# Differential attention on one core: the difference of two softmaxes taken on the products' outputs

## The edit

For a differential unit the two rows of exponentials are no longer combined before they are transposed. Both rows are transposed (twice as many blocks), ACT copies both to `PTb`, and both are multiplied by the values, into columns 0 to 127 and 128 to 255 of the unit's bank. ACT still copies the first product to `ob`. A new DVE step, `difference(s - 5)`, placed between the round and `normal(s - 1)` of step s, adds factor * second product, read from PSUM, to it. The operation on the rows of exponentials (L3480) is gone; the reciprocal and the factor stay. The signal `u_nrm` of a differential unit now comes from `difference`. Transposes of differential units wait for the exponentials alone, and `pv(u)` waits for the difference of unit u - 2 in place of ACT's copy of its output.

```diff
@@ attn_pe @@
         def tr(u):
             i, h, diff = UNITS[u]
-            pe.wait_ge(*(u_nrm if diff else u_exp).val((l, u)))
+            pe.wait_ge(*u_exp.val((l, u)))
...
-            for c in range(1 if diff else 2):
+            for c in range(2):
                 for j in range(i + 1):
...
             if diff and u >= 2:
-                pe.wait_ge(*u_out.val((l, u - 2)))
+                pe.wait_ge(*u_nrm.val((l, u - 2)))
...
             if diff:
-                for j in range(i + 1):
-                    m = pe.matmul(ps[6 + u % 2][:, 0:128], PTb[:, u % 4, 0, j * 128:(j + 1) * 128], vt[:, j, 512 + 128 * h:640 + 128 * h],
-                                  start=(j == 0), stop=(j == i))
+                for c in range(2):
+                    for j in range(i + 1):
+                        m = pe.matmul(ps[6 + u % 2][:, 128 * c:128 * c + 128], PTb[:, u % 4, c, j * 128:(j + 1) * 128],
+                                      vt[:, j, 512 + 128 * h:640 + 128 * h], start=(j == 0), stop=(j == i))
@@ attn_dve @@
-                v.wait_ge(*V.val())
-                v.scalar_tensor_tensor(out=p0, in0=p1, scalar=s_[:, 6:7], in1=p0, op0=ALU.mult, op1=ALU.add).then_inc(*u_nrm.inc((l, u)))
...
+        def difference(u):
+            i, h, diff = UNITS[u]
+            o = ob[:, i, 128 * h:128 * h + 128]
+            v.wait_ge(*u_out.val((l, u)))
+            v.scalar_tensor_tensor(out=o, in0=ps[6 + u % 2][:, 128:256], scalar=stt_[:, u % 4, 6:7], in1=o, op0=ALU.mult,
+                                   op1=ALU.add).then_inc(*u_nrm.inc((l, u)))
...
             at += REST[s]
+            if 5 <= s < 21:
+                difference(s - 5)
             if 1 <= s < 33:
                 normal(s - 1)
```

More of the change, by code:

```diff
@@ L2976, in _program @@
     u_exp = Signal(sem("unit_exp"), UL)
-    u_nrm = Signal(sem("unit_norm"), UL)
+    u_nrm = Signal(sem("unit_norm"), [(l, u) for l in range(2) for s in range(33) for u in (s - 5, s - 1) if 0 <= u < 16 and u == s - 5 or u >= 16 and u == s - 1])
     u_tr = Signal(sem("unit_T"), UL)
@@ L3357, in pv @@
             if diff and u >= 2:
-                pe.wait_ge(*u_out.val((l, u - 2)))
+                pe.wait_ge(*u_nrm.val((l, u - 2)))
             if not diff and h == 0:
-                pe.wait_ge(*(u_out.val((l, 14 + i)) if i < 2 else q_y.val((l, i - 2))))
+                pe.wait_ge(*(u_nrm.val((l, 14 + i)) if i < 2 else q_y.val((l, i - 2))))
             if diff:
-                for j in range(i + 1):
-                    m = pe.matmul(ps[6 + u % 2][:, 0:128], PTb[:, u % 4, 0, j * 128:(j + 1) * 128], vt[:, j, 512 + 128 * h:640 + 128 * h],
-                                  start=(j == 0), stop=(j == i))
+                for c in range(2):
+                    for j in range(i + 1):
+                        m = pe.matmul(ps[6 + u % 2][:, 128 * c:128 * c + 128], PTb[:, u % 4, c, j * 128:(j + 1) * 128],
+                                      vt[:, j, 512 + 128 * h:640 + 128 * h], start=(j == 0), stop=(j == i))
             else:
@@ L3484, in attn_dve @@
         n0 = first_of[l, "out"]
+        def difference(u):
[4 more added lines that the diff above has]
+                                   op1=ALU.add).then_inc(*u_nrm.inc((l, u)))
         def squares(i):
-            v.wait_ge(*u_out.val((l, 4 * i + 3)))
+            v.wait_ge(*u_nrm.val((l, 4 * i + 3)))
             v.wait_ge(*V.val())
```

## The program it belongs to

```python
def diff_mixer(q, k, v, lam, lam_init, g_subln):
    ...
        logits = jnp.einsum('bqhcd,bshcd->bchqs', qb, k,
                            preferred_element_type=jnp.float32) * scale
        logits = jnp.where(admissible[None, None, None], logits, -jnp.inf)
        p = jax.nn.softmax(logits, axis=-1)
        attn = p[:, 0] - lam * p[:, 1]
        return jnp.einsum('bhqs,bshe->bqhe', attn.astype(v.dtype), v)
    ...
    return rms_norm(out, g_subln) * (1.0 - lam_init)
```

## Baseline

| | before |
|---|---|
| median of 3 runs | 2996.53 us (2991.65 to 2999.09) |
| the profiled execution, time | 2998.16 us |
| its span, first to last instruction | 2996.0 us |
| mean granted TensorE clock | 0.958 of 2.4 GHz |
| PE, DVE, ACT busy | 93%, 59%, 38% |

### One profiled run, no edit

The page is one execution under the profiler, slowest core; times in us unless marked ns, Lnnn a source line. Parts: engine busy times, 40 slices in busy tenths (PEclk is TensorE's granted clock), DMA queues, the critical chain, the costliest instruction groups (busy, mean ns, idle before and its releaser), DMA issues.

```text
span 2996.0 us, 41851 instructions
## 1 busy us (share of the span) xinstructions
PE 2791.6 (93%) x16898; PEld 2135.4 (71%) x16898; DVE 1764.9 (59%) x3210; ACT 1136.5 (38%) x2004; POOL 151.2 (5%) x139
## 2 busy tenths in 40 slices
PE   7998877888999999999988998999999997999998
PEld 4887765776666766666645765888888774888887
DVE  4257866665777777767647698433333599443333
ACT  3322233222145555656532336432223336432222
POOL 0000000000012222222210000000000000000000
PEclk9998887889999999999999998999999998999999
DMA  6210001423359889999877230222313330222412
GB/s 227 85 57 22 1 1 45 118 60 117 134 207 346 341 342 343 357 364 342 332 281 273 99 106 1 85 92 93 120 60 120 108 115 12 85 71 78 141 53 74
DMA packets 186541, 442.37 MB, mean 148 GB/s; under 512 B 21283, under 2 KB 110694, under 8 KB 167014
## 3 DMA queue, kind: packets, MB, share of 16 engines
q1 hardware_dynamic: 161862, 396.59, 36.9%
q0 software_dynamic: 18720, 33.60, 2.9%
q10 hardware_dynamic: 5760, 9.44, 0.9%
HBM read 426.43 MB, written 38.29 MB: 155 GB/s over the span
## 4 chain that ended last, share of the span: by engine, by line
PE 68%; DVE 8%; DMA 5%; ACT 2%; issue 2%; POOL 0%; ACTq 0%; SPq 0%; POOLq 0%; DVEq 0%
PE ps L296 15%; PE ps L298 15%; PE ps L297 15%; PE ps L2496 6%; DMA hg<-h_rows,idx 2%; PE ps L2012 2%; DMA ring<-in_ew 2%; PE ps L1504 2%; PE ps L2522 2%; DVE Pb L3463 1%; PE ps L2735 1%; PE ps L2216 1%; PE ps L3368 1%; DVE bi L3267 1%; DMA yr<-y_rows 1%
## 5 line engine op out<-in xcount | busy, mean ns | idle before, releaser
L2945 DVE TENSOR_TENSOR wf<-ring,wf 128x1024 fp32r<-128x1024 f32 (+1 forms) x152 | 181.7, 1196 | 312.2 <-ACT wf L2941 311.9
L2941 ACT ACTIVATE wf<-ring 128x1024 fp32r<-128x1024 f32 (+1 forms) x152 | 156.8, 1033 | 345.1 <-PE ps L298 345.1
L296 PE MATMUL ps<-hxh,wf 128*128 128x512 f32 (+1 forms) x736 | 279.9, 380 | 2.3 <-DVE hxl L3096 2.3
L297 PE MATMUL ps<-hxl,wf 128*128 128x512 f32 (+1 forms) x736 | 279.5, 380 | 0.0
L298 PE MATMUL ps<-hxh,wf 128*128 128x512 f32 (+1 forms) x736 | 279.5, 380 | 0.0
L2434 DVE TENSOR_TENSOR spA<-ring,spA 128x1024 fp32r<-128x1024 f32 x156 | 184.6, 1221 | 106.2 <-ACT spA L2429 106.2
L2496 PE MATMUL ps<-ring,hdT 128*128 128x512 f32 x520 | 235.8, 596 | 0.8 <-issue 0.8
L2429 ACT ACTIVATE spA<-ring 128x1024 fp32r<-128x1024 f32 x156 | 157.9, 1054 | 50.6 <-DMA ring<-in_ew 41.6
L2434 DVE TENSOR_TENSOR spB<-ring,spB 128x1024 fp32r<-128x1024 f32 x104 | 124.0, 1220 | 68.6 <-ACT spB L2429 68.6
L2496 PEld LDWEIGHTS ps<-ring,hdT 128*128 128x128 f32 x520 | 94.3, 191 | 94.9 <-issue 91.9
L296 PEld LDWEIGHTS ps<-hxh,wf 128*128 128x128 f32 x736 | 138.4, 188 | 29.1 <-DVE hxl L3096 2.7
(11 more groups left out here) (617 smaller groups left out, 6187.1 us busy)
## 6 DMA issues: line engine op xcount, KB each, us to landing
ring<-in_ew SPq DMA_DIRECT2D x65, 2048.0 KB, 12.0
ring<-in_ew SPq DMA_DIRECT2D x65, 1024.0 KB
ring<-in_w_in SPq DMA_DIRECT2D x17, 2048.0 KB, 7.9
ring<-in_w_gate SPq DMA_DIRECT2D x20, 1024.0 KB, 5.5
ring<-in_w_up SPq DMA_DIRECT2D x20, 1024.0 KB, 8.0
ring<-in_w_down SPq DMA_DIRECT2D x16, 1024.0 KB, 5.0
adaw<-in_ada_w SPq DMA_DIRECT2D x24, 512.0 KB, 6.4
ring<-in_w_out SPq DMA_DIRECT2D x6, 2048.0 KB, 9.1
```

The lines of the kernel that those rows point to most:

```text
L296: pe.matmul(o, lhs[0], rhs[0], start=start, stop=False)
L297: pe.matmul(o, lhs[0], rhs[1], start=False, stop=False)
L2941: act.activation(item_part(n)[0], item_raw(n), ACT.Copy).then_inc(*w_hi.inc(n))
L2945: v.tensor_tensor(item_part(n)[1], item_raw(n), f(item_part(n)[0]), ALU.subtract).then_inc(*w_lo.inc(n))
```

## On the chip

New time over old: 1.0026, so close to no change.

| | before | after |
|---|---|---|
| median of 22 runs each | 2993.20 us (2985.30 to 3001.86) | 3000.12 us (2992.20 to 3010.15) |
| ratio, after to before | | 1.0026, 95% interval 1.0016 to 1.0035 |
| profiled execution, time (span) | 2998.16 us (2996.0) | 3009.22 us (3007.1) |
| attention stage, layer 0 / layer 1 | 98.8 / 100.4 us | 107.2 / 102.2 us |

The change costs 0.26% (0.16 to 0.35%), about 7 us. The stage is counted here from the end of the last rotated query row (the start of the memset that follows L3310) to the first instruction of the output projection (L296). The two stages together went from 199.2 to 209.4 us, +10.2 us of the +11.1 us of the profiled spans. That is more than the 6.9 us between the medians, and lies inside their interval (4.8 to 10.5 us).

A forecast was written before the change was run, and what follows sets the result against it. VectorE was taken to bound the differential half, with TensorE becoming the bound from unit 8. Per layer 2.1 - 1.0 + 1.9 = +3.0 us, two layers +6 us on the 2996.5 median: 3002.5 us, range 2991 to 3013.

The forecast's parts named there:

- VectorE's own costs: Differential half: combinations save 7.5 us, waits for the factor 1.8, differences add 4.3; VectorE's work falls 5.0 us per layer.
- ScalarE at nothing: Sixteen more copies per layer on ScalarE, at most 0.6 us each, were costed at nothing.
- TensorE's tally: Scores of unit 8 to those of unit 21: 35.4 us of TensorE work against 33.3 us of time, 2.1 short.
- The lead of 1.0 us at unit 8: Up to unit 8 VectorE still bounds and its shorter steps gain about 1.0 us per layer, subtracted from the cost.
- The wait of `pv(u)` for the difference: Product of unit u waits for the difference of unit u - 2; not in the sum, 1 us per layer in rival 1.
- rival 1: TensorE bounds earlier and dearer: 6.3 us per layer, +13 us, 3009; decides from about 4.5 us per layer; chance 0.26.
- The low clock, 1.9 us at unit 8: If TensorE's clock rises as late as before, its gaps no longer hide it around unit 8: 1.9 us per layer added.
- rival 4: An even exchange: the clock rises before unit 8, +1.1 us per layer and less, 2998.5 us; chance 0.10.
- The signs that it named: Differential half: TensorE nearly fully busy from step 8, VectorE with gaps, transposes' wait gone; separate signs would show rivals.
- rival 2: The clock stays low or falls again: about 4 us per layer above the forecast, +14 us, 3010.5; chance 0.09.
- It stays to the end of the stage: The +3.0 us per layer persists to the stage's end, since VectorE is full from step 20 to 24.
- Rival 3: VectorE stays the bound in the differential half and the change gains 5.0 us per layer, 2986.5 us; chance 0.13.

The follow-up runs named there:

- e3: Changed kernel, with the difference reading ob instead of the PSUM bank, so products no longer wait for it (result incomplete): 2992.30 us, ratio 0.9994.
- e1: Kernel before, without the combination of the two rows of exponentials (L3480), so the second softmax is missing: 2978.24 us, ratio 0.9949.
- e2: Kernel before, with both rows of a differential unit transposed and copied, the second copy unused: 2999.45 us, ratio 1.0019.
- e5: Changed kernel, with the difference of unit s - 5 moved ahead of the round in VectorE's step s, result complete: 2996.88 us, ratio 1.0020.
- e7: Kernel before, with the combination (L3480) moved from VectorE to GpSimd as two operations, result complete: 2996.77 us, ratio 1.0015.
- e6: e5 with the second row's product cut to its first block of 128 keys (result incomplete): 2989.12 us, ratio 0.9990.
- e9: Kernel before, with the combination on GpSimd for 12 of 16 units, units 8, 10, 12 and 14 left on VectorE: 2999.87 us, ratio 1.0034.

## Looking back

### Why the prediction was right, and where its steps were off

The forecast was +6 us and 3002.5, "within 0.3%"; measured are +6.9 us, 3000.12, ratio 1.0026 (the forecast started from the 2996.5 of 3 runs, and 22 runs have 2993.2). The sign holds, the size by the medians does, and the bound did pass over to TensorE. But the sum left out what cost most, the wait for the difference, and part of the agreement is luck: without that wait (e3) the cost is gone. By its steps:

- *VectorE bounds the differential half.* Shown by e1: 8.7 us less per layer without 16 operations.
- *VectorE's own costs.* The difference was taken at 0.27 us to the next start; in the profile it lasts 0.34 us and the next operation starts 0.26 us after it (2497.84 to 2498.10). L3478 now takes 0.14 us to the next start, as taken. Through the differential half of layer 1 VectorE's busy time fell from 48.96 to 45.59 us, by 3.4 where 5.0 was worked out from slots; this counts durations, which overlap, and not slots.
- *ScalarE at nothing.* e2 carries all the added copies, and the added transposes, at +0.8 to 0.9 us of the first stretch per layer. Nearly right.
- *TensorE's tally.* 35.4 us were worked out for the scores of unit 8 to those of unit 21. It took 36.6 us in both layers of e3, where nothing held it (2484.18 to 2520.75 in layer 1), and 37.0 in layer 1 of the changed kernel (2502.17 to 2539.21), but 38.9 in its layer 0. As a tally of work it is right to 3 or 4%; an instruction of the 128-column products takes 0.112 us where 0.108 was taken from the plain ones. The chain of waits of the changed kernel shows one step of it, 1.06 + 0.81 + 1.34 us, with no other engine in it:

```profile
2515.77 1.06 PE ps L3341 x4
2516.83 0.81 PE ps L3351 x6
2517.64 1.34 PE ps L3364 x12
2518.98 1.06 PE ps L3341 x4
```

- *The lead of 1.0 us at unit 8.* The sum starts at TensorE's scores of unit 8. In the changed kernel they come 0.7 us later than before (17.3 against 16.6 us into the stage), in e3 2.2 us earlier (14.4). So the term had two errors. VectorE gains more than was worked out: the differences start only at step 5, so steps 1 to 4 lose a combination of 0.27 us each with nothing in its place, which makes 4 x 0.38 + 3 x 0.24 = 2.2 us. And the wait took 2.9 us of it.
- *The wait of `pv(u)` for the difference.* The forecast's sum had it at nothing; only rival 1 had 1 us for it. This is the step that failed. The prediction looked at what stands in front of the difference for VectorE's sake, and not at what TensorE's product would stand behind: VectorE's scores and a round of 1.4 us. TensorE waited 2.5 and 2.8 us for it, and e3 puts the wait with all that it draws after it at 5.1 and 3.4 us per layer in the first stretch. e5 puts the place behind the round at 3.6 and 1.8 us of that. The rest stays with the wait even ahead of the round.
- *The low clock, 1.9 us at unit 8.* In layer 0 it came as forecast in size and place: the clock was at 0.50 up to 21.6 us into the stage, 4.3 us past the scores of unit 8, and units 8 to 21 took 2.3 us more than in e3. In layer 1 it didn't: the clock was up at 17.1, and they took 0.4 us more. In both layers the clock had first risen at about 11 and 10 us, 9 to 10 us earlier than before, and fallen again. In e3 it rose at 10.4 and 8.7 us and stayed up through the differential half.
- *The sum.* Up to the scores of unit 21 the changed kernel is 6.1 and 4.5 us behind before, where +3.0 was forecast; e3 is 1.0 and 1.1 us behind, which is the +1.1 of rival 4. The two stages cost 10.2 us in both pairs of profiles, where 6 was forecast.
- *The signs that it named.* TensorE is busy near the whole of the windows, VectorE has gaps, and the transposes no longer wait for it: as named. But TensorE waited for the difference for more than 1 us per layer, the sign of rival 1, and in layer 0 the clock was at 0.50 beyond unit 8, the sign of rival 2.
- *"It stays to the end of the stage."* Not so. +5.1 and +3.4 us at the end of the first stretch became +8.3 and +1.9 at the end of the stage. The tail, left out of the sum, is worth +3.2 and -1.5 us. All kernels pause for 2.25 us in it, and its length goes by how long the clock is at 0.50 after that: 37.0 us with no fall (layer 1 of e3, layer 0 of e7), 38.6 with 3.4 us of it, 40.0 to 40.2 with 6.8 and 41.8 with 10.2. Layer 1 of before, layer 0 of the changed kernel, and layer 1 of e3:

```profile
2545.91:2552.73 6.82, 6.49 (x25) 4.89 (x25) 4.16 (x13) 2.31 (x8) 0.00 (x0) 0.50 0.00 0
```

```profile
1867.08:1877.32 10.24, 10.24 (x40) 7.12 (x38) 4.13 (x13) 3.58 (x11) 0.00 (x0) 0.50 0.00 0
```

```profile
2538.00:2567.00 29.00, 24.57 (x198) 21.26 (x197) 11.73 (x33) 20.70 (x50) 0.00 (x0) 1.00 0.00 1
```

- *The rivals.* Rival 3 (a gain) had for it that the clock would rise earlier, and it did, but TensorE's work was all there. Rival 4, the even exchange, is what e3 shows. Rival 1 has the right mechanism beside TensorE's bound, and it was to decide from about 4.5 us per layer, where the loss at unit 21 was 6.1 and 4.5; its total of +13 us was too high. As for rival 2, in e2, with the transposes alone, the clock rose no sooner than before, and with the products as well (e3) it rose 10 us sooner. The same ten microseconds, 10 to 20 us into layer 1's stage, in e2 and in e3:

```profile
2481.40:2491.40 10.00, 8.82 (x33) 5.63 (x34) 9.62 (x38) 5.20 (x22) 0.00 (x0) 0.50 0.00 0
```

```profile
2479.80:2489.80 10.00, 7.99 (x56) 5.53 (x54) 9.76 (x38) 7.48 (x31) 0.00 (x0) 1.00 0.01 2
```

TensorE was busy for 8.82 us at the low clock and for 7.99 at the full one. e1, with neither added transposes nor added products, rose as early as e3, at 8.6 us in layer 0 and 8.7 in layer 1 (and fell again at 12 us, for 6.8 us):

```profile
2472.99:2476.40 3.41, 1.76 (x13) 0.97 (x11) 3.34 (x14) 2.19 (x9) 0.00 (x0) 1.00 0.00 0
```

What e1 and e3 share is that VectorE's combination is gone and the transposes no longer wait for it, so the early rise needs no added products. The Trainium skill, "TensorE: Matmul & The Clock Gate", part "PE-mode transpose", has it that transposes do not count as busy for the clock as matmuls do; the pair of e2 and e3 agrees with it but doesn't show it, since e3 also frees the transposes from VectorE, and e1 rises as early by that alone.

So the cost has two parts. TensorE's added work cancels VectorE's saving (shown by e3 against before, and by e6 against e5), and the wait for the difference makes the loss, a good half of it by its place behind a round (shown by e3 and e5). How this loss divides between the pauses themselves and the low clock after them is not separated by any run; in layer 0 the low clock past unit 8 goes with 2.3 us. The tails are part of the time and repeat; their length goes by the low clock in them, but why that lasts 0 to 10.2 us after an equal pause stays open.

### What to carry to other kernels

Before work is moved off a full engine, count the receiving engine's instructions over the same steps at their start-to-start price: here 35.4 us of work against 33.3 us of time said that nothing could be gained. Where a step is put behind unrelated work in an engine's order, ask who waits for it and what that one has queued: the place of one short operation, 0.26 us to the next start, was worth 3.6 and 1.8 us per layer (e5), and the wait for it 5.1 and 3.4 (e3). An idle engine is no free place if the chain goes through it: time through it counts, not its load.

### What the runs showed of the hardware

- Stage length and clock repeated for a kernel. Two executions of each of three kernels gave stages that agree within 0.2 us, and rises and falls of the clock, from its first rise in the stage on, that lie within 0.5 us of each other, while the work ahead of them moved their start by up to 9.4 us.
- The pause of 2.25 us in the tail, 28 times in these profiles, was followed by a clock of 0.50 for 3.4, 6.8 or 10.2 us, and twice by no fall (layer 1 of e3, layer 0 of e7). Such a pause is not needed for a fall: in e1 the clock fell for 6.8 us where TensorE's longest pause since its rise was 1.22 us. Nor is it enough: a pause of 3.38 us in layer 0 of e9 was followed by no fall for 12 us. Nothing here explains which it will be.
- Executions of both kernels spread over 17 to 18 us; with 22 runs of each, the ratio was known to 0.1% either way.
- GpSimd took 1.56 us for a multiplication by a column and 1.27 us for an addition of 128 x 512 float32, where VectorE takes 0.75 us for both in one.
